# Sample rows of the second feed-forward product summed as 128 rows, and weight sums placed behind additions

## The edit

In the second product the output of the sample rows is kept and added up as 128 rows over the quarters, and its two halves are summed once per output half at the end, instead of in every quarter. In the first mixed pair of a quarter (`p % 4 == 0`) VectorE makes three low parts, then the addition of P67, then the first weight sum and the addition of P5, then the second and third weight sum, and the fourth behind the addition of P4. ScalarE copies C11 out before two high parts, no longer behind them.

```diff
@@ -1898,22 +1898,15 @@
                     hi_until(AT[("wo", 0)] + 1)
 
 
-            def keep_tokens(kind, f, nh, copy, low, last_piece):
-
-                for t in range(NT):
-                    if copy:
-                        free(run(out_t[:, t, 512 * nh:512 * nh + 512], full(act, (kind, *f, nh, t))[:, :]), (kind, *f, nh, t))
-                out = full(act, (kind, *f, nh, NT))
-                if low >= 1:
-                    prev = ("wo", 0, NT) if low == 1 else ("wo", 1, NT) if low == 2 else ("w2", (low - 3) // 2, (low - 3) % 2, NT)
-                    evacuated(act, prev)
-                run(half_s[:, :], out[TS:2 * TS, :]).then_inc(S["low_rows"], 1)
-                hi_until(last_piece + 3)
+            def keep_low_rows():
+
+                run(half_s[:, :], full(act, ("wo", 0, NT))[TS:2 * TS, :]).then_inc(S["low_rows"], 1)
+                hi_until(AT[("wo", 1)] + 3)
 
             hi_until(AT[("wo", 0)] + 3)
             for t in range(NT):
                 square((1, t, 0), full(act, ("wo", 0, t))[:, :], left_sum(1, t))
-            keep_tokens("wo", (), 0, False, 0, AT[("wo", 1)])
+            keep_low_rows()
             evacuated(act, ("wo", 0, NT))
             square((1, NT, 0), out_t[0:TS, NT, 0:512], left_sum(1, NT))
 
@@ -1985,14 +1978,30 @@
                     hidden_hi(2 * p - 2, 2 * p)
                 else:
                     hi_units(3)
-                hi_units(2)
+                if p % 4:
+                    hi_units(2)
                 act.wait_ge(S["w1_done"], 2 * p)
                 act.wait_ge(S["w1s_done"], 2 * p)
                 free(run(stage_tok[:, 0, 0, :], full(act, ("C11", p))[:, 0:HN]), ("C11", p))
                 evacuated(act, ("C11", p))
+                if p % 4 == 0:
+                    hi_units(2)
                 hi_units(4)
                 evacuated(act, ("P4", p))
                 hidden_hi(2 * p + 1, 2 * p + 1)
+
+            def keep_rows(nh):
+
+                for t in range(NT + 1):
+                    free(run(out_t[:, t, 512 * nh:512 * nh + 512], full(act, ("w2", 0, nh, t))[:, :]), ("w2", 0, nh, t))
+
+            def last_low_rows(nh):
+
+                evacuated(act, ("w2", QF - 1, nh, NT))
+                if nh == 0:
+                    evacuated(act, ("wo", 1, NT))
+                run(half_s[:, :], out_t[TS:2 * TS, NT, 512 * nh:512 * nh + 512]).then_inc(S["low_rows"], 1)
+                act.wait_ge(S["rows_summed"], nh + 1)
 
             for f in range(QF):
                 if f:
@@ -2004,21 +2013,26 @@
                 else:
                     act.wait_ge(S["mix_lo"], 4)
                     hi_until(AT[("w2", 2)] + 1)
-                keep_tokens("w2", (f,), 0, f == 0, 2 + 2 * f, AT[("w2", 1)])
+                if f == 0:
+                    keep_rows(0)
+                    hi_until(AT[("w2", 3)] + 1)
                 if f:
                     hi_units(4)
                 if f < QF - 1:
                     hi_units(4)
-                    keep_tokens("w2", (f,), 1, f == 0, 3 + 2 * f, 0)
+                    if f == 0:
+                        keep_rows(1)
                     hi_units(1)
             act.wait_ge(S["w1_done"], 2 * DFF // 256)
             act.wait_ge(S["w1s_done"], 2 * DFF // 256)
             for t in range(NT + 1):
                 evacuated(act, ("w2", QF - 1, 0, t))
+                if t == NT:
+                    last_low_rows(0)
                 square((3, t, 0), out_t[0:rows_of(t), t, 0:512], left_sum(3, t))
             for t in LATE:
                 if t == NT:
-                    keep_tokens("w2", (QF - 1,), 1, False, 1 + 2 * QF, 0)
+                    last_low_rows(1)
                 evacuated(act, ("w2", QF - 1, 1, t))
                 square((3, t, 1), out_t[0:rows_of(t), t, 512:D], sum_of(3, t))
                 root(3, t)
@@ -2521,23 +2535,30 @@
                 add(u2_kept[:, :], "P6", p, p1_kept[:, :])
                 if p % 4:
                     hidden_lo(2 * p - 2, 2 * p)
+                    if sums:
+                        weight_sums(p + 1, (3,))
+                    lo_units(2)
                 else:
-                    lo_units(2)
-                    weight_sums(p + 1, (1, 2))
+                    lo_units(3)
+                add(u3_kept[:, :], "P67", p, p1_kept[:, :])
+                if p % 4 == 0:
+                    weight_sums(p + 1, (1,))
+                else:
+                    if sums:
+                        weight_sums(p + 1, (4,))
                     lo_units(1)
-                if sums:
-                    weight_sums(p + 1, (3,))
-                lo_units(2)
-                add(u3_kept[:, :], "P67", p, p1_kept[:, :])
-                if sums:
-                    weight_sums(p + 1, (4,))
-                lo_units(1)
                 dve.wait_ge(S["w1_hi"], 2 * p)
                 dve.wait_ge(S["w1s_hi"], 2 * p)
                 add(stage_tok[:, 1, 1, :], "P5", p, u3_kept[:, :])
+                if p % 4 == 0:
+                    weight_sums(p + 1, (2, 3))
                 lo_units(1)
                 add(stage_tok[:, 1, 0, :], "P4", p, u3_kept[:, :])
-                lo_units(2)
+                lo_units(1)
+                if p % 4 == 0:
+                    weight_sums(p + 1, (4,))
+                    lo_units(3)
+                lo_units(1)
                 evacuated(dve, ("C11", p))
                 add(stage_tok[:, 0, 1, :], "P53", p, u2_kept[:, :])
 
@@ -2559,17 +2580,9 @@
                     if f or nh:
                         lo_units(4)
                     if f:
-                        for t in range(NT):
+                        for t in range(NT + 1):
                             free(nc.vector.tensor_tensor(out_t[:, t, s], full(dve, ("w2", f, nh, t))[:, :], out_t[:, t, s],
                                                          ALU.add), ("w2", f, nh, t))
-                    dve.wait_ge(S["low_rows"], 3 + 2 * f + nh)
-                    y = out_t[0:TS, NT, s]
-                    if f:
-                        link(nc.vector.tensor_tensor(y, y, half_s[:, :], ALU.add))
-                        free(nc.vector.tensor_tensor(y, full(dve, ("w2", f, nh, NT))[0:TS, :], y, ALU.add), ("w2", f, nh, NT))
-                    else:
-                        free(nc.vector.tensor_tensor(y, full(dve, ("w2", f, nh, NT))[0:TS, :], half_s[:, :], ALU.add),
-                             ("w2", f, nh, NT))
                     if f == 0:
                         lo_until(AT[("w2", 2 * nh + 1)] + 3)
                     elif nh == 0:
@@ -2580,17 +2593,25 @@
             for t in range(NT):
                 dve.wait_ge(S["squares"], SQUARE[3, t, 0] + 1)
                 nc.vector.tensor_tensor(out_t[:, t, 0:512], out_t[:, t, 0:512], gate_p[:, 0:512], ALU.mult)
+            def add_low_rows(nh):
+
+                dve.wait_ge(S["low_rows"], 3 + nh)
+                y = out_t[0:TS, NT, 512 * nh:512 * nh + 512]
+                nc.vector.tensor_tensor(y, y, half_s[:, :], ALU.add).then_inc(S["rows_summed"], 1)
+                dve.wait_ge(S["rows_summed"], nh + 1)
+
+            add_low_rows(0)
             gate_rows(3, 0)
             left_means(3)
             f, right = QF - 1, slice(512, D)
             for j, t in enumerate(LATE):
                 r = rows_of(t)
                 y, g = out_t[0:r, t, right], gated_right[0:r, j % 2, :]
+                y_all = out_t[:, t, right]
+                free(nc.vector.tensor_tensor(y_all, full(dve, ("w2", f, 1, t))[:, :], y_all, ALU.add), ("w2", f, 1, t))
+                evacuated(dve, ("w2", f, 1, t))
                 if t == NT:
-                    dve.wait_ge(S["low_rows"], 3 + 2 * f + 1)
-                    link(nc.vector.tensor_tensor(y, y, half_s[:, :], ALU.add))
-                free(nc.vector.tensor_tensor(y, full(dve, ("w2", f, 1, t))[0:r, :], y, ALU.add), ("w2", f, 1, t))
-                evacuated(dve, ("w2", f, 1, t))
+                    add_low_rows(1)
                 link(nc.vector.tensor_tensor(g, y, (gate_p if t < NT else gate_s)[0:r, right], ALU.mult))
                 rstd_of(3, t)
                 if j == 0:
```

## What the kernel has to compute

```python
h = rms_norm(x, ln2_pre_l) * (1 + sc2) + sh2
f = jnp.square(jax.nn.relu(h @ w_ff1_l)) @ w_ff2_l
x = x + g2 * rms_norm(f, ln2_post_l)
```

## Where the time went without the edit

| what | value |
|---|---|
| median of three runs | 835.02 us (833.44 to 836.53) |
| profiled execution: time, span | 836.17 us, 834.5 us |
| granted TensorE clock, mean | 0.984 |
| busy: TensorE, VectorE, ScalarE | 786.7 us (94%), 508.2 us (61%), 378.3 us (45%) |
| chain that ended last, TensorE's share | 82% |

### One profiled run, no edit

One profiled execution on the slowest core, in us unless ns is written; L12 is line 12 of the kernel. 1 busy time (PEld: TensorE's weight loads), 2 busy tenths in 40 slices (PEclk: granted clock), 3 DMA queues, 4 the chain that ended last, 5 costly groups with the idle time before them and its releaser, 6 DMA issues.

```text
span 834.5 us, 12954 instructions
## 1 busy us (share of the span) xinstructions
PE 786.7 (94%) x4728; PEld 631.7 (76%) x4728; DVE 508.2 (61%) x1012; ACT 378.3 (45%) x760; POOL 113.9 (14%) x160
## 2 busy tenths in 40 slices
PE   6899989999989989799989999999999999999997
PEld 2577567788745666568769988899888998899885
DVE  0532777999768975434656752397246954388465
ACT  4544533234356754323664532377124762168431
POOL 2034302349523330010000000000000000000000
PEclk9999999999988999999999999999999999999999
DMA  8924520313349889753323123033311341132603
GB/s 308 365 79 130 172 69 0 113 51 102 102 150 330 267 298 354 253 199 121 107 101 102 63 89 101 10 128 116 101 51 51 102 151 52 51 102 101 214 1 114
DMA packets 70370, 112.14 MB, mean 134 GB/s; under 512 B 7506, under 2 KB 32670, under 8 KB 70170
## 3 DMA queue, kind: packets, MB, share of 16 engines
q1 hardware_dynamic: 64194, 96.34, 34.4%
q0 software_dynamic: 4224, 10.37, 3.8%
q10 hardware_dynamic: 1888, 4.59, 1.5%
HBM read 103.88 MB, written 9.09 MB: 135 GB/s over the span
## 4 chain that ended last, share of the span: by engine, by line
PE 82%; DVE 6%; DMA 5%; ACT 3%; issue 2%; SPq 1%; DVEq 0%; POOL 0%; ACTq 0%
PE bank L889 79%; PE bank L892 3%; DMA raw<-in_ada_w 3%; DMA pages<-in_cache_k 1%; DVE w_split L2039 1%; DMA raw<-in_w_in 1%; ACT w_split L1537 1%; SPq L683 1%; DVE w_split L602 1%; DVE keys L2039 0%; ACT stage L1562 0%; ACT h_raw L1562 0%; DVE act_lo L2039 0%; DVE tok_lo L2039 0%; DVE probs L2303 0%
## 5 line engine op out<-in xcount | busy, mean ns | idle before, releaser
L889 PE MATMUL bank<-w_split,hid_hi 128*128 128x512 f32 x512 | 158.9, 392 | 0.0
L889 PE MATMUL bank<-tok_hi,w_split 128*128 128x288 f32 x640 | 135.4, 298 | 9.0 <-DVE stage L2508 5.0
L889 PEld LDWEIGHTS bank<-tok_hi,w_split 128*128 128x128 f32 x640 | 105.5, 189 | 11.1 <-DVE w_split L2039 5.6
L889 PEld LDWEIGHTS bank<-w_split,hid_hi 128*128 128x128 f32 x512 | 96.0, 188 | 20.7
L889 PE MATMUL bank<-act_hi,w_split 128*128 128x512 f32 (+1 forms) x288 | 101.0, 409 | 1.9 <-DVE act_lo L2039 1.8
L889 PE MATMUL bank<-w_split,hid_lo 128*128 128x512 f32 x256 | 100.1, 391 | 0.0
L889 PE MATMUL bank<-tok_lo,w_split 128*128 128x288 f32 x320 | 94.7, 296 | 0.0
L2039 DVE TENSOR_TENSOR w_split<-raw,w_split 128x512 fp32r<-128x512 f32 x84 | 55.7, 686 | 50.2 <-ACT w_split L1562 49.5
L1562 ACT ACTIVATE w_split<-raw 128x512 fp32r<-128x512 f32 x84 | 50.2, 622 | 69.8 <-PE bank L889 69.6
L602 DVE TENSOR_TENSOR w_split<-raw,w_split 128x2048 fp32r<-128x2048 f32 (+2 forms) x21 | 46.6, 2219 | 39.3 <-ACT w_split L1537 39.1
L889 PEld LDWEIGHTS bank<-act_hi,w_split 128*128 128x128 f32 (+1 forms) x288 | 53.7, 186 | 21.3 <-issue 7.1
(11 more groups left out here) (279 smaller groups left out, 1427.8 us busy)
## 6 DMA issues: line engine op xcount, KB each, us to landing
raw<-in_w_ff SPq DMA_DIRECT2D x32, 1024.0 KB, 5.4
raw<-in_ada_w SPq DMA_DIRECT2D x18, 1024.0 KB, 5.8
raw<-in_w_in SPq DMA_DIRECT2D x10, 1024.0 KB, 5.6
pages<-in_ada_w SPq DMA_DIRECT2D x6, 1024.0 KB, 8.0
pages<-in_cache_k SPq DMA_DIRECT2D x24, 256.0 KB, 5.9
v_pages<-in_cache_v SPq DMA_DIRECT2D x24, 256.0 KB, 5.4
raw<-in_w_out SPq DMA_DIRECT2D x4, 1024.0 KB, 7.4
x_in<-in_x_prompt SPq DMA_DIRECT2D x1, 2048.0 KB, 10.3
```

Source lines behind the costliest of these rows:

```text
L889: return nc.tensor.matmul(out, lhsT, rhs, start=start, stop=stop, skip_group_check=True)
```

## On the chip

New time over old: 1.0066, so slower.

The changed kernel took 840.9 us (median of nine runs, 837.01 to 844.37); the kernel before took 833.98 us in as many runs beside it. The two medians lie 6.9 us apart; the ratio estimated from all of these runs is 1.0066, with a 95% interval of 1.0044 to 1.0088: slower by about 5.5 us (3.7 to 7.3). The profiled execution took 844.37 us, its span is 842.7 us, and TensorE's mean granted clock in it is 0.977, against 0.984 before.

What follows compares the result with a forecast made beforehand. The prediction took TensorE as back to back in the mixed quarters but for VectorE's additions: old waits of 5.0 us go, new ones come, net +2 us over three quarters, the end covered; 836.8 us, range 832.5 to 839.5.

Steps and rivals of the forecast that it cites:

- The old wait goes, the addition of P5 coming right after its product: First mixed pair of each quarter: TensorE's wait for the addition emptying P5's bank goes, 5.0 us at most in all.
- VectorE pauses some 1.2 us and enters the second pair later: First mixed pair: two additions precede their finished products, so VectorE enters the second at about 550.2 us, against 549.0 us.
- P67 then waits about 2.5 us for the addition of P6; each quarter is 0 to 1 us later: Second pair: P6's addition ends near 553.4 us, P67 is ready at 551 us; net 0 to 1 us later per quarter.
- Three quarters make +2 us: Mixed quarters together: the net 0 to 1 us per quarter, old wait gone and new wait added, totals +2 us.
- VectorE's delay at the end is covered: Kernel's end: two late halvings delay VectorE by almost 3 us, which its waits for the last tokens' products should just cover.
- Slower by over 0.5% at one chance in ten: Whole kernel: chance 0.10 of being slower by over 0.5%, against 0.78 within 0.5% and 0.12 faster.

## Afterwards

### Why the kernel became slower, and where the prediction fell short

**The cause.** (P1, P6, C11, P67, P5, P4 and P53 are the seven products of a pair in TensorE's order.) In the first mixed pair of a quarter the change puts two additions of VectorE ahead of weight sums. It removes TensorE's wait there (1.68 us by the trace, once in each of three quarters), but VectorE reaches those additions before TensorE has finished the products and pauses 0.71 and 0.50 us. VectorE has hardly any other idle time up to the second pair, so its later additions come 1.35 us later, and TensorE, which now comes sooner, waits longer in the second pair than it did in the first. That costs 0.82 to 0.96 us a quarter, 2.71 us in three. On top, TensorE's granted clock falls to 0.50 for about 3 us with the longer wait, for another 0.75 to 1.2 us each time. Together: 5.34 us from the first mixed pair to the end by the traces, a ratio of 1.0066 by the times. With the new order of the pair alone, without the 128 sample rows, the kernel took 841.1 us, a ratio of 1.0076, so the order makes the loss. With two weight sums put where VectorE paused, the first pause went, the second pair's waits shrank to 1.07 and 0.45 us, and the kernel took 835.26 us, a ratio of 1.0003 (0.9978 to 1.0028): the loss went with the lateness. Nothing was won either, since waits of 1.52 us in all stand in place of the old 1.68 us.

**Point by point.** The prediction was 836.8 us, 1.8 us above the 835.02 us before, with a range to 839.5 us. The measured 840.9 us lies above that range and the loss of about 5.5 us is three times the one forecast. The mechanism was right; the size was not.

- *The old wait goes, the addition of P5 coming right after its product.* Right: it started 4.79 us after that of P6, against 7.33 us before, and no wait for it is left.
- *VectorE pauses some 1.2 us and enters the second pair later.* Right: 0.71 and 0.50 us, and its last addition of the first pair starts 1.35 us later.
- *P67 then waits about 2.5 us for the addition of P6; each quarter is 0 to 1 us later.* Right in size where the clock held: 0.82 to 0.96 us a quarter. The place was incomplete: C11, one product sooner, waits 1.93 us for ScalarE's copy of P1, and P67 then for what is left. When the copy alone was moved ahead, P67 waited the whole 2.6 us for VectorE, and the kernel stayed slower (ratio 1.0046, 1.0009 to 1.0084).
- *Three quarters make +2 us.* This is the term that failed. The new waits alone make 2.71 us, measured with TensorE kept busy in the wait by 14 products of no use, and the falls of the clock add 2.63 us in the changed kernel's trace. The prediction had no term for the clock, which had stayed at 1.00 after the old wait, and gave no reason why it should hold after a longer one.
- *VectorE's delay at the end is covered.* Right, though almost 3 us was too much: VectorE's addition of the token behind the sample rows comes 12.58 us ahead of that of the last token, against 14.26 us before, so it is 1.68 us late. VectorE still waits 1.94 us for the last token's product, and 6.0 us follow after it in both kernels.
- *Slower by over 0.5% at one chance in ten.* Too low: by the traces the loss is 0.3% without the falls of the clock and 0.6% with three.

**The clock.** In the changed kernel's trace the fall came with all three new waits of 1.93 us; with the new order alone, with two of three, and there the quarter without the fall took 98.63 us and one with it 99.50 us. With the copy of P1 moved ahead it came with one of three waits of 2.62 us. It came with none of the three waits of 1.68 us of the kernel before, and none of those of 1.07 and 0.45 us with the pauses filled. So in these traces a wait of 1.93 or 2.62 us came with the fall in some quarters and without it in others. With 14 products of no use in the wait it came in none of three quarters. The mean granted clock over all executions agrees: 0.9847 before (25 executions), 0.9806 changed (nine), 0.9845 with the products of no use (ten). The Trainium skill, "TensorE: Matmul & The Clock Gate", section "HAM oscillation — how this bites in real kernels", describes a kernel whose waits between bursts of products bring the clock to half again and again. The trace agrees in part: the granted clock falls to 0.50 and products take 0.44 us and more in place of 0.29 us, but here with six of nine such waits and not with every one.

**What ScalarE's copy shows.** P1's last product in the second pair started at 550.38 us, and ScalarE began its copy only at 553.66 us, behind a high part that had waited for the fourth weight sum, a hidden tile and one more high part. The Trainium skill, "TensorE: Matmul & The Clock Gate", section "Architectural detail: the array is 16× 32×32, not 1× 128×128", calls the queues of ScalarE and VectorE strictly first in, first out. The trace agrees: with the copy put ahead in program order it started at 550.31 us, some 0.4 us after P1's end.

**What stays open.** What decides whether the clock falls after a given wait was not settled; three quarters in each trace are few. The times of the kernel with TensorE kept busy (ratio 1.0050, 1.0016 to 1.0085) do not by themselves part the clock's share from the whole; the stretches of the traces and the granted clocks do.

### What to carry to other kernels

An addition that is moved ahead to release the matmul engine sooner can gain nothing where its own engine is almost full: if it now waits for its input, that pause can come back at the next bank, as it did here. Fill the pause with work that is ready, and count the engine's queue up to the next release before trusting that a wait is gone. And look one wait further: a copy that seems to bind may only hide the next engine's lateness.

### What was not expected of the hardware

A wait of TensorE of 1.93 us, with products at full rate ahead of it, came with a granted clock of 0.50 for some 3 us in five of six cases, a wait of 2.62 us in one of three, and the wait of 1.68 us before the change in none of three. A quarter with a fall took 0.75 to 1.2 us more than the same quarter without one (99.50 against 98.63 us in one trace), about as much as the longer wait adds. With fourteen products of no use in the wait (2.01 us) the clock stayed at 1.00 in all three quarters.
